# Wide matmuls of one mixing step fed as a single stream across its stage borders, with branch gates one step ahead and the first half of the output projection split

**Trace summary.** How to read it: one execution, slowest core, us unless ns; L and a number is a source line. 1 busy time by engine, 2 the same in 40 slices (tenths; PEclk the granted TensorE clock), 3 DMA queues, 4 the chain that set the end, 5 groups by cost and what they waited for, 6 DMA issues and landing times.

```text
span 3848.6 us, 60754 instructions; the slowest of 8 cores (3832.8 to 3848.6 us)
## 1 busy us (share of the span) xinstructions
PE 3588.2 (93%) x20944; PEld 1699.8 (44%) x20944; DVE 1400.8 (36%) x2380; ACT 1233.9 (32%) x2291; POOL 409.7 (11%) x924
## 2 busy tenths in 40 slices
PE   7999999999889899898878998989889999999998
PEld 3444444444344444444444444444444444444453
DVE  2222222222264454546345545454542222222232
ACT  3112111122243635436233354452622221222221
POOL 1032222221000000011100000010010000000000
PEclk9999999999999999999969999999999999999999
DMA  9577767766434333251953332424364111011110
GB/s 181 130 141 166 158 152 172 155 138 145 135 117 143 121 127 137 99 187 69 243 198 132 132 132 100 174 78 160 104 223 149 50 66 61 33 56 66 53 48 25
DMA packets 118505, 477.04 MB, mean 124 GB/s; under 512 B 21999, under 2 KB 22784, under 8 KB 88896
## 3 DMA queue, kind: packets, MB, share of 16 engines
q1 hardware_dynamic: 59520, 328.12, 25.6%
q0 software_dynamic: 58688, 145.04, 17.6%
HBM read 430.96 MB, written 101.97 MB: 138 GB/s over the span
## 4 chain that ended last, share of the span: by engine, by line
PE 80%; DVE 6%; DMA 4%; issue 4%; ACT 4%; POOL 1%; DVEq 0%; ACTq 0%; SPq 0%; POOLq 0%
PE ps L378 74%; PE ps L1014 2%; DMA s_wring<-wsc 2%; PE ps L969 2%; ACT s_xb L1120 2%; DVE s_op L1026 1%; DVE s_oa L1128 1%; DMA s_stg<-wms 1%; PE ps L412 1%; POOL s_gst L427 1%; ACT s_Sb L1095 1%; DMA wsc<-s_stg 1%; DVE s_va L912 1%; PE ps L1038 1%; DVE s_rec L1024 0%
## 5 line engine op out<-in xcount | busy, mean ns | idle before, releaser
L378 PE MATMUL ps<-s_xnT,s_wring 128*128 128x512 bf16 (+1 forms) x2880 | 638.7, 367 | 62.3 <-DMA s_wring<-wsc 27.7
L378 PE MATMUL ps<-s_xnT,s_w2b 128*128 128x512 bf16 x2816 | 615.3, 380 | 1.5 <-DVE s_xnT L419 1.5
L378 PE MATMUL ps<-s_xnT,s_w1b 128*128 128x512 bf16 x2816 | 614.9, 380 | 0.0
L599 ACT ACTIVATE s_tmpf<-ps 128x512 f32<-128x512 f32 x352 | 209.1, 594 | 1191.2 <-PE ps L378 1188.0
L601 DVE TENSOR_TENSOR s_gT<-ps,s_tmpf 128x512 bf16<-128x512 f32 x352 | 243.5, 692 | 952.5 <-PE ps L378 875.8
L378 PE MATMUL ps<-s_wring,s_xnT 128*128 128x512 bf16 (+1 forms) x1728 | 401.7, 382 | 28.3 <-DVE s_va L912 16.7
L378 PEld LDWEIGHTS ps<-s_xnT,s_w2b 128*128 128x128 bf16 x2816 | 274.7, 98 | 330.8 <-issue 5.3
L378 PEld LDWEIGHTS ps<-s_xnT,s_w1b 128*128 128x128 bf16 x2816 | 274.6, 98 | 329.0 <-issue 3.4
L378 PEld LDWEIGHTS ps<-s_xnT,s_wring 128*128 128x128 bf16 x2880 | 254.1, 101 | 355.7 <-issue 111.0
L378 PE MATMUL ps<-s_w1c,s_gT 128*128 128x512 bf16 x1408 | 313.5, 382 | 0.0
L378 PE MATMUL ps<-s_w2c,s_gT 128*128 128x512 bf16 x1408 | 310.1, 379 | 0.0
(11 more groups left out here) (135 smaller groups left out, 3150.2 us busy)
## 6 DMA issues: line engine op xcount, KB each, us to landing
s_wring<-wsc SPq DMA_DIRECT2D x198, 1024.0 KB, 5.4
s_stg<-wms POOLq DMA_DIRECT2D x88, 256.0 KB, 5.9
wsc<-s_stg POOLq DMA_DIRECT2D x88, 256.0 KB, 4.1
s_stg<-w2s POOLq DMA_DIRECT2D x66, 256.0 KB, 5.6
w2b<-s_stg POOLq DMA_DIRECT2D x66, 256.0 KB, 3.9
s_rring<-xp SPq DMA_DIRECT2D x32, 512.0 KB, 10.3
hA<-s_rring SPq DMA_DIRECT2D x32, 512.0 KB, 9.2
s_hb<-hA SPq DMA_DIRECT2D x8, 2048.0 KB, 10.5
```

The source lines that it names most:

```text
L378: ins = e.matmul(out_ap, lhsT=l, rhs=r, start=(start and i == 0), stop=(stop and i == n - 1))
L599: S.op("act", (lambda e, b=bg_, tb=tb, T=T: e.activation(out=tmpf[:, tb, 0:T], in_=bank(b)[:, 0:T], func=AF.Silu)), reads=[("ps", bg_)], w ...
```

**Old kernel.**

- time, median of 3 runs: 3849.76 us (3848.74 to 3957.64)
- the profiled execution: 3850.12 us, span of its slowest core 3848.6 us
- spans of the 8 cores: 3832.8 to 3848.6 us
- granted TensorE clock, mean per core: 0.978 to 0.983
- TensorE busy: 3588.2 us, 93% of the span
- VectorE, ScalarE, GpSimd busy: 1400.8, 1233.9, 409.7 us
- chain that ended last: TensorE 80%, VectorE 6%, DMA 4%, ScalarE 4%, issue 4%, GpSimd 1%

**Computes.**

```python
h = x + 0.5 * swiglu_ffn(rms_norm(x, norm_ffn1), w_ffn1_in, w_ffn1_out)
n = rms_norm(h, norm_mix)
q_a, k_a, v_a, r_a, f_a, q_b, k_b, v_b, g_a, g_b = split_projection(n, w_in)
# token mixer A: gated linear attention, 4 heads, chunked, with a running state
o_a, s_new = gla_branch(q_a, k_a, v_a, r_a, f_a, w_gla_gate, b_gla_gate, gla_norm, s0)
# token mixer B: 16 heads, own 64-token chunk + previous 8 chunks, relative bias
o_b = band_attention_prompt(qh, kh, vh, attn_rel_bias)
...
mixed = (jax.nn.sigmoid(g_a) * (o_a @ w_branch_gla)
         + jax.nn.sigmoid(g_b) * (o_b.reshape(B, T, ATT_WIDTH) @ w_branch_att))
h = h + mixed @ w_out
h = h + 0.5 * swiglu_ffn(rms_norm(h, norm_ffn2), w_ffn2_in, w_ffn2_out)
```

**Modification.** The narrow work of attention and of linear attention is fed from one generator, `wide`: first `proj_gla`, then all 16 gate and product groups (`merges`). It holds at two named points, "ob" (the products that need attention's result) and "oa" (those that need linear attention's), until the caller allows them. Gate group n+1 is issued before product group n, so gates 0 and 1 can run in the attention stage and gates 8 and 9 in the linear-attention stage. The last steps of attention, behind its last unit, feed 4 wide matmuls each; the steps before feed 130 rather than 134 in all. Refills of the ring in this part are issued behind the second product of a block rather than when a block is taken. In the first half of the output projection, contraction blocks 0 to 6 of all four token groups run first, into four banks, and then block 7 of each with its eviction.

```diff
--- before.py
+++ after.py
@@ -350,16 +350,21 @@
         prompts = [Tile("p", q_, t_) for q_ in range(NSEQ) for t_ in range(NT)]
         sample = Tile("s", 0, 0)
 
-        def getw(parts):
-            i = ws.taken
-            assert MIX_BLOCKS[i % NMIX] == parts, (i, parts)
-            while ws.issued < min(NMIX * len(order2), i + LOOKAHEAD + 1):
+        def ring_fill(upto):
+            while ws.issued < upto:
                 j = ws.issued
                 slot = j % NSLOT
                 jb = j % NMIX
                 S.op("sp", (lambda e, slot=slot, jb=jb: e.dma_start(out=ring[:, slot, :], in_=wsc[jb])),
                      reads=[("wsc", jb, q_) for q_ in range(4)], writes=[("wring", slot)], dma=True)
                 ws.issued += 1
+
+        def getw(parts, fill=True):
+            i = ws.taken
+            assert MIX_BLOCKS[i % NMIX] == parts, (i, parts)
+            if fill:
+                ring_fill(min(NMIX * len(order2), i + LOOKAHEAD + 1))
+            assert ws.issued > i
             ws.taken += 1
             slot = i % NSLOT
             return ring[:, slot, :].rearrange("p (k n) -> p k n", k=8), ("wring", slot)
@@ -368,7 +373,7 @@
             return getw(((name, c0, n),))
 
         def wk2(name1, c1, name2, c2, n):
-            return getw(((name1, c1, n), (name2, c2, n)))
+            return getw(((name1, c1, n), (name2, c2, n)), fill=False)
 
         def mmgroup(out_ap, pairs, reads, writes, start=True, stop=True):
             def fn(e):
@@ -385,6 +390,43 @@
                 part = pairs[i0:i0 + step]
                 mmgroup(out_ap, part, reads, writes, start=(i0 == 0), stop=(i0 + len(part) == n))
                 yield len(part)
+
+        class Stream:
+
+
+            def __init__(self, gen):
+                self.gen, self.due, self.hold, self.ready, self.live = gen, 0.0, None, set(), True
+
+            def step(self):
+                if self.hold is not None and self.hold not in self.ready:
+                    return None
+                self.hold = None
+                try:
+                    v = next(self.gen)
+                except StopIteration:
+                    self.live = False
+                    return None
+                if isinstance(v, str):
+                    self.hold = v
+                    return 0
+                return v
+
+            def feed(self, amount):
+                self.due = min(self.due, 4.0) + amount
+                while self.due > 0:
+                    v = self.step()
+                    if v is None:
+                        return
+                    self.due -= v
+
+            def upto(self, name):
+                while self.live and self.hold != name:
+                    self.step()
+
+        def woven(main, stream, total):
+
+            for w in main:
+                stream.feed(total * (1 if w is None else w))
 
         def weave(main, dense, total):
 
@@ -1056,12 +1098,75 @@
                         op_turn((u - DEPTH - 1) // R - 1)
                     if DEPTH <= u < len(units) + DEPTH:
                         att_pv(u - DEPTH)
-                    yield
-
-            weave(attention(), proj_gla(), 134.0 / (2 * len(units)))
+                    yield tail if u >= len(units) else 1
+
+            step_ = 130.0 / (2 * len(units))
+            tail = 4.0 / step_
+            oakeys = [("oaT", s) for s in subs]
+            obkeys = [("qbT", c, s) for c in range(8) for s in subs]
+
+            def merges():
+                S.enter("mixT")
+                held_ = {}
+
+                def block(i):
+                    if i not in held_:
+                        col, bname = ((7184, "wba") if i < 4 else (6160, "wbg"))
+                        held_[i] = wk2("win", col + (i % 4) * 256, bname, (i % 4) * 256, 256)
+                    return held_[i]
+
+                def gate(n):
+                    w, kw = block(n // 2)
+                    c, tb = n % 2, n % 2
+                    b1 = ps_alloc("E" if n < 10 else "A")
+                    yield from mmpieces(bank(b1)[:, 0:T], [(w[:, k, c * 128:(c + 1) * 128], xnT[:, k, 0:T]) for k in range(8)],
+                                        nkeys + [kw], [("ps", b1)])
+                    S.op("act", lambda e: e.activation(out=tmpf[:, tb, 0:T], in_=bank(b1)[:, 0:T], func=AF.Tanh, scale=0.5),
+                         reads=[("ps", b1)], writes=[("tmpf", tb)])
+
+                def product(n):
+                    w, kw = block(n // 2)
+                    c, tb, m = n % 2, n % 2, n % 8
+                    srcT, skeys = (obT, obkeys) if n < 8 else (oaT, oakeys)
+                    b2 = ps_alloc("E" if n < 8 else "A")
+                    yield from mmpieces(bank(b2)[:, 0:T], [(w[:, k, 256 + c * 128:256 + (c + 1) * 128], srcT[:, k, 0:T]) for k in range(8)],
+                                        skeys + [kw], [("ps", b2)])
+                    if n < 8:
+                        S.op("dve", lambda e: e.scalar_tensor_tensor(
+                            out=mixT[:, m, 0:T], in0=tmpf[:, tb, 0:T], scalar=1.0, in1=bank(b2)[:, 0:T], op0=ALU.add, op1=ALU.mult),
+                            reads=[("ps", b2), ("tmpf", tb)], writes=[("mixT", m)])
+                    else:
+                        S.op("dve", lambda e: e.scalar_tensor_tensor(
+                            out=tmpf[:, tb, 0:T], in0=tmpf[:, tb, 0:T], scalar=1.0, in1=bank(b2)[:, 0:T], op0=ALU.add, op1=ALU.mult),
+                            reads=[("ps", b2), ("tmpf", tb)], writes=[("tmpf", tb)])
+                        S.op("dve", lambda e: e.tensor_tensor(out=mixT[:, m, 0:T], in0=tmpf[:, tb, 0:T], in1=mixT[:, m, 0:T], op=ALU.add),
+                             reads=[("tmpf", tb), ("mixT", m)], writes=[("mixT", m)])
+                    if c == 1:
+                        ring_fill(min(NMIX * len(order2), ws.taken + LOOKAHEAD))
+
+                yield from gate(0)
+                for n in range(16):
+                    if n + 1 < 16:
+                        yield from gate(n + 1)
+                    if n == 0:
+                        yield "ob"
+                    if n == 8:
+                        yield "oa"
+                    yield from product(n)
+
+            def wide():
+                yield from proj_gla()
+                yield "gla"
+                yield from merges()
+
+            stream = Stream(wide())
+            stream.ready.add("gla")
+            woven(attention(), stream, step_)
+            stream.upto("ob")
+            stream.ready.add("ob")
 
             
-            for n_ in ("oa", "oaT", "xb", "mixT"):
+            for n_ in ("oa", "oaT", "xb"):
                 S.enter(n_)
             sbase = (4 * t) if kind == "p" else 0
 
@@ -1157,38 +1262,9 @@
                          reads=[("dec", NS)], writes=[("dec", 0)])
                 yield
 
-            
-            oakeys = [("oaT", s) for s in subs]
-            obkeys = [("qbT", c, s) for c in range(8) for s in subs]
-
-            def merge(col, bname, srcT, skeys, first_, pool):
-                for mp in range(4):
-                    w, kw = wk2("win", col + mp * 256, bname, mp * 256, 256)
...
-            weave(gla(), merge(7184, "wba", obT, obkeys, True, "E"), 128.0 / (5 * NS + 2))
+            woven(gla(), stream, 128.0 / (5 * NS + 2))
+            stream.upto("oa")
+            stream.ready.add("oa")
 
             more = i2 + 1 < len(order2)
             if more:
@@ -1200,7 +1276,7 @@
             into_sample = more and order2[i2 + 1].kind == "s"
             if into_sample:
                 cache_load()
-            for n_, _ in enumerate(merge(6160, "wbg", oaT, oakeys, False, "A")):
+            for n_, _ in enumerate(iter(stream.step, None)):
                 if not more and n_ % 4 == 0:
                     next(w2early, None)
             if not more:
@@ -1209,10 +1285,17 @@
             mkeys = [("mixT", m) for m in range(8)]
             for half in range(2):
                 w, kw = wk("wo", half * 512, 512)
+                banks = [ps_alloc("A") for _ in range(NS)]
+
+                def wo_mm(s, k0, k1, w=w, kw=kw, banks=banks):
+                    mmgroup(bank(banks[s])[:TP, :], [(mixT[:, k, s * 128:s * 128 + TP], w[:, k, :]) for k in range(k0, k1)],
+                            mkeys[k0:k1] + [kw], [("ps", banks[s])], start=(k0 == 0), stop=(k1 == 8))
+                if half == 0:
+                    for s in range(NS):
+                        wo_mm(s, 0, 7)
                 for s in range(NS):
-                    b = ps_alloc("A")
-                    mmgroup(bank(b)[:TP, :], [(mixT[:, k, s * 128:s * 128 + TP], w[:, k, :]) for k in range(8)],
-                            mkeys + [kw], [("ps", b)])
+                    wo_mm(s, 7 if half == 0 else 0, 8)
+                    b = banks[s]
                     hv = h[:TP, s, half * 512:(half + 1) * 512]
                     S.op("dve", (lambda e, hv=hv, b=b: e.scalar_tensor_tensor(
```

**Outcome.** Change in run time: -0.97%.

The changed kernel took 3810.91 us (median of 17 runs, lowest 3807.08) against 3849.76 us before in the same series. The ratio is 0.9903, 95% interval 0.9883 to 0.9922: about 1% faster, 39 us. In some executions of most kernels the cores of a die ran for a time at a lower granted clock (the highest of the 17 is 4286 us); all ratios leave those out, and a time given "by the ratio" is the ratio times 3849.76 us. The profiled execution has spans of 3793.3 to 3808.2 us over the cores; the mean granted TensorE clock is 0.981 to 0.983.

The account below looks back on a forecast made before the run. TensorE was taken as the bound but not full, so only idle time could be won: 1.7 + 1.3 + 0.8 = 3.8 us for each of 8 prompt tiles, 30 us, giving 3820 us, range 3800 to 3842.

Parts of the forecast that it names:

- Eight matmuls fewer in the dense stretch: Merge behind linear attention: the dense stretch behind the last transposed block's eviction shrinks from 120 to 112 matmuls, 1.7 us a tile.
- the output projection's split: Output projection: the split takes the 13.9 us of waits for the last mixed block, 1.7 us a tile, 0.9 given back.
- Waits on tanh and on the first products' evictions: Mixing step: gates a step ahead win a third of 21.5 us tanh and 10.9 us eviction waits, 11 us, 1.3 a tile.
- A product without a gate in front of it behind linear attention's last transposed block: Merge's opening: a branch product replaces the gate group of 8 that hid most of the 1.22 us eviction, and waits bare.
- The rival: Attention's tail: filler delays it, tanh stalls TensorE some 0.4 us in 8 groups; about 3 us a tile lost, 3874 us; no separate chance.
- The sample tile: The short sample tile beside the 8 prompt tiles: no gain was counted for it.

**Why the prediction was right, and where its reasons were not.**

The forecast was 3820 us, within 2%, range 3800 to 3842; measured 3811 us, a ratio of 0.990. The gain is 39 us where 30 were forecast, in the right place and from the right kind of time, with one kind that the sum did not have.

Two terms are used below. The mixing pass runs from the first tile's first attention scores to the last tile's output projection; its lengths are means over the 8 cores of one execution. Low clock is the time that a stretch lost because TensorE was granted less than its full clock: its length times one minus the granted clock, an upper bound.

**The main cause.** The gain comes from 16 gate matmuls that fill the tail of attention, together with the order (gates a step ahead) that lets them stand there. Neither does it alone. The mixing pass took 1798.8 us before and 1761.8 us with the change, and TensorE stood idle in it for 187.4 and 149.4 us. With the output projection's split alone on the kernel before, it took 1790.1 us with 178.8 us idle. The other three kernels below have the split too:

- gates kept out of attention's tail, all else of the change kept: 1811.0 us, idle 179.8 us;
- each stage with its old wide matmuls, gates a step ahead within it: 1798.2 us, idle 179.8 us;
- the stream still crossing from stage to stage, each gate directly before its product: 1800.5 us, idle 178.0 us.

So none of the three won any idle time beyond the split's; what makes their passes 8 to 21 us longer than the split's is of the size of their extra low clock (7 to 23 us). With both parts 29.4 us of idle time go, and the pass is 28.3 us shorter. In the third kernel only 8 gate matmuls can stand in attention's tail, so it changes the order and halves the filling, and the two were not told apart. The one part that stands by itself is the split: 8.7 us alone, 11.8 us when taken from the changed kernel. The change also moved the refills of the weight ring and the feeding rates of attention. They win nothing by themselves, since the second of the three kernels has them; whether the changed kernel needs them was not tested.

**Eight matmuls fewer in the dense stretch, 1.7 us a tile, and the output projection's split, 1.7 less 0.9.** Both terms held. The merge (the gates and products behind linear attention) fell from 27.80 to 25.00 us a prompt tile: 8 matmuls of 0.217 us and the wait of 1.74 us for the last mixed block make 3.5, and 0.7 came back as low clock. The output projection grew by 0.66 us, where 0.9 was given.

**Waits on tanh and on the first products' evictions, 1.3 us a tile.** This is the term that was mis-sized. Beyond the 8 matmuls above it was to be the gain of attention and linear attention, and these two stages together gave 3.12 us a prompt tile (attention +1.62, linear attention -4.74). Most of what was missing is the clock, which the sum did not have: before, the idle tail of attention was followed by wide matmuls at 0.43 us each, and low clock cost up to 14.8 us in attention and linear attention over the pass. With the change it costs 2.3 us there, 1.56 us a tile less. What is left, 1.56 us, is near the 1.3 that was forecast. The profile before showed it, as a granted clock of 0.95 in linear attention's stretch and 8 wide matmuls that took 3.41 us; the forecast passed over both.

**The reason given for that term holds only in part.** It said that gates a step ahead take a third of the waits on tanh and eviction away, 11 of 32.4 us. In the changed kernel they fell further, to 14.1 us (6.5 on tanh, 7.6 on evictions), but not through the order alone. With the gates ahead and nothing in attention's tail, the tanh waits fell from 21.5 to 7.5 us, while waits on the products' evictions rose from 10.9 to 22.9 us and those on linear attention's normed output from 10.7 to 19.0. The wait was handed on: in that kernel's trace a product's eviction stood in VectorE's queue behind nine instructions of linear attention, the first four of which had waited 2.52 us for GpSimd, and ran 4.4 us after its matmuls. The Trainium skill, "TensorE: Matmul & The Clock Gate", section "Architectural detail", calls the queues of ScalarE and VectorE strict first in, first out; the trace agrees, with that eviction. With attention's tail filled as well, the wait on the normed output was 6.4 us. Shown is that the waits shrink so only with both parts. Why the evictions then wait less was not tested by itself.

**A product without a gate in front of it behind linear attention's last transposed block** was foreseen: TensorE's wait there rose from 3.9 to 13.6 us. That moving a gate back would pay was not borne out. With gate 9 moved there to cover it the kernel took 3825 us and its mixing pass 9.7 us more than the changed one's. The wait on the normed output rose from 6.4 to 20.2 us and ate what was won: linear attention and merge together lost 2.9 us. The rest is in attention (3.1 us) and in the sample tile (4.0), and its cause is open.

**The rival** (the filler delays attention's tail, a gate's tanh stalls TensorE on two banks, 3874 us) did not come: attention grew by 1.62 us a tile for 3.5 us more work, and the waits on tanh fell. A kernel slower than before did come when the gates were kept out of attention's tail, by 0.43%, but not by stalls: its idle time in the pass was 179.8 us against 187.4 before, and its low clock up to 36.7 us against 14.8.

**The sample tile** was put at nothing and lost 5.0 us, 3.6 of it before its attention. The split alone on the kernel before already lost 3.2 us there. In the slowest core's chain, loads of the cached values (`vone<-cv`, 7.9 to 9.8 us each, one behind the other) and of `ckst<-ck` stand there, and TensorE waits 3.71 us for the last. The kernel before has a weight load and `Sf<-st` in that place. The wait for `ckst` stands on two of the 8 cores only, so it is not the whole cause, which is open.

**What to carry to other kernels.**

Independent matmuls are worth most at a border where a dependent chain drains: here they won the idle time and most of the low clock behind it. A wait that a new order removes from one engine has to be looked for in the next in-order queue before it is booked as a gain. Here the gates ahead alone, and half the filling without them, each won nothing, and the whole filling with the order won 28 us, so take parts out of the changed kernel as well as adding them to the kernel before. Give a stage's granted clock below 1 its own term in the sum.

**What the runs showed of the hardware.**

Short idle times were followed by a fall of TensorE's clock to its 1.2 GHz level. Behind the bare wait in the changed kernel, TensorE in order of time:

```profile
1588.85 0.61 PE L454 MATMUL ps<-s_identb,s_oa 128*128 128x128 bf16 x8 [0.75 <-DVE s_oa L1233]
1591.22 3.24 PE L383 MATMUL ps<-s_oaT,s_wring 128*128 128x512 bf16 x8 [1.76 <-DVE s_oaT L461]
1594.29 1.89 PE L383 MATMUL ps<-s_xnT,s_wring 128*128 128x512 bf16 x8
```

The 8 matmuls at 1591.22 take 3.1 us up to the next group, the 8 after them 1.7 us; the idle times ahead were 0.75 and 1.76 us. It did not happen in every tile: the same wait stands in all 8 prompt tiles, and on this core the merge took 24.3 to 24.4 us in four of them and 24.8 in the last, all at a granted clock of 1.00, and 25.7 to 26.0 us at 0.93 to 0.95 in the other three. The Trainium skill, "TensorE: Matmul & The Clock Gate", section "The HAM clock gate", gives a wide matmul (512 columns) 0.427 us at 1.2 GHz and 0.216 us at 2.4 GHz; these traces agree, with 3.41 us for 8 and 24.35 us for 112. What such falls cost differed widely between kernels of the same work: up to 7.8 us over the prompt tiles in the changed kernel, up to 36.7 us with the gates kept out of attention's tail, where TensorE's idle time (179.8 us) was hardly more than with the split alone (178.8 us, low clock up to 13.6).
